# A streamed decoder layer: each weight unit stored as two column halves and moved as 256 rows of 4 KB

## The edit

The packed stream in memory gets the shape units x 2 x 128 x 1024 instead of units x 128 x 2048: for every unit first the left 1024 columns of all 128 partitions, then the right ones. The transfer of a unit reads two rows of 4 KB for each partition, 512 KB apart, and writes them side by side into the same buffer. The pieces of the first and of the last unit take their columns from the half in which they lie. Buffers, semaphores and what is done with the units stay as they are.

```diff
--- before.py
+++ after.py
@@ -365,7 +365,7 @@
             sp.dma_start(own_sb[:, :], x_own).then_inc(x_loaded, 16)
             for i in range(2):
                 c = slice(i * UNIT // 2, (i + 1) * UNIT // 2)
-                sp.dma_start(w_st[:, 0, c], w_stream[0, :, c]).then_inc(first_loaded[i], 16)
+                sp.dma_start(w_st[:, 0, c], w_stream[0, i]).then_inc(first_loaded[i], 16)
             for i in range(2):
                 k = slice(i * KT // 2, (i + 1) * KT // 2)
                 sp.dma_start(xr[:, k, :], x_rest[:, k, :]).then_inc(rest_loaded[i], 16)
@@ -377,10 +377,13 @@
                 if u >= RING:
                     sp.wait_ge(unit_done, u - RING + 1)
                 if u < U_END - 1:
-                    sp.dma_start(w_st[:, u % RING, :], w_stream[u]).then_inc(w_loaded[u % RING], 16)
+                    sp.dma_start(w_st[:, u % RING, :].rearrange("p (b n) -> p b n", b=2),
+                                 w_stream[u].rearrange("b p n -> p b n")).then_inc(w_loaded[u % RING], 16)
 
             for i, (c0, c1) in enumerate(zip(LAST_PIECES, LAST_PIECES[1:])):
-                sp.dma_start(w_st[:, (U_END - 1) % RING, c0:c1], w_stream[U_END - 1, :, c0:c1]).then_inc(last_loaded[i], 16)
+                b = c0 // (UNIT // 2)
+                at_ = slice(c0 - b * UNIT // 2, c1 - b * UNIT // 2)
+                sp.dma_start(w_st[:, (U_END - 1) % RING, c0:c1], w_stream[U_END - 1, b, :, at_]).then_inc(last_loaded[i], 16)
             for n in range(GATES - 1):
                 sp.wait_ge(result_ready, n + 1)
                 sp.dma_start(out[:, n, :], gated[:, n, :]).then_inc(stored, 16)
@@ -1138,7 +1141,7 @@
                 units.append(cut(block, UK))
         else:
             units.append(cut(w_ple[:, own], PLE_DIM // P))
-    return np.ascontiguousarray(np.stack(units))
+    return np.ascontiguousarray(np.stack(units).reshape(U_END, P, 2, UNIT // 2).transpose(0, 2, 1, 3))
 
 
 def kernel(x, p, positions, pre_norm_g, w_in, b_forget, sinks, w_o_fox, w_o_swa, w_out, post_norm_g, w_ple, w_ple_gate):
```

## The program it belongs to

```python
h = rms_norm(x, pre_norm_g[i])
proj = jnp.einsum('bsd,dn->bsn', h, w_in[i])
(q_a, k_a, v_a, z_a, f_a, q_b, k_b, v_b, z_b, g_a, g_b) = jnp.split(proj, cuts, axis=-1)
...
y_a = y_a.reshape(B, S, FOX_WIDTH) * jax.nn.silu(z_a)
y_a = jnp.einsum('bsc,cd->bsd', y_a, w_o_fox[i])
...
y_b = y_b.reshape(B, S, SWA_WIDTH) * jax.nn.silu(z_b)
y_b = jnp.einsum('bsc,cd->bsd', y_b, w_o_swa[i])

merged = jax.nn.sigmoid(g_a) * y_a + jax.nn.sigmoid(g_b) * y_b
out = jnp.einsum('bsd,de->bse', merged, w_out[i])
x = x + rms_norm(out, post_norm_g[i])

e = jnp.einsum('bsp,pd->bsd', p[i].astype(x.dtype), w_ple[i])
gate = jax.nn.sigmoid(jnp.einsum('bsd,de->bse', x, w_ple_gate[i]))
x = x + gate * e
```

## Where the time went without the edit

| what | value |
|---|---|
| time, median of 3 runs | 406.42 us |
| profiled execution | 408.78 us, span of its slowest core 406.9 us |
| spans of the 8 cores | 401.7 to 406.9 us |
| TensorE busy | 375.9 us (92%) |
| VectorE, ScalarE, GpSimd busy | 100.4, 104.8, 21.2 us |
| DMA packets, bytes, mean rate | 19464, 132.12 MB, 325 GB/s |
| main queue's share of 16 engines' span | 96.7% |
| transfers of 1024 KB from the stream | 121, 16.5 us median from issue to landing |

### Profiler output for the unedited kernel

The page is one execution under the profiler, slowest core; times in us unless marked ns, Lnnn a source line. Parts: engine busy times, 40 slices in busy tenths (PEclk is TensorE's granted clock), DMA queues, the critical chain, the costliest instruction groups (busy, mean ns, idle before and its releaser), DMA issues.

```text
span 406.9 us, 5653 instructions; the slowest of 8 cores (401.7 to 406.9 us)
## 1 busy us (share of the span) xinstructions
PE 375.9 (92%) x2328; PEld 225.5 (55%) x2328; DVE 100.4 (25%) x240; ACT 104.8 (26%) x224; POOL 21.2 (5%) x32
## 2 busy tenths in 40 slices
PE   3476999999999999999999999999999999967886
PEld 3165683755747474747657857774774444423444
DVE  3566211531341423121213130223200110000301
ACT  3821506052242314132232132132311110000211
POOL 0493100000000000000000000000000000000000
PEclk9887999999999999999899898988999999999999
DMA  7999999999999999999999999999989999999992
GB/s 207 328 336 337 345 330 339 344 333 326 348 343 335 340 346 340 339 338 330 341 337 321 324 342 338 329 322 309 318 279 297 341 342 348 340 338 341 345 340 107
DMA packets 19464, 132.12 MB, mean 325 GB/s; under 512 B 2160, under 2 KB 2800, under 8 KB 3952
## 3 DMA queue, kind: packets, MB, share of 16 engines
q1 hardware_dynamic: 19440, 131.76, 96.7%
HBM read 131.49 MB, written 0.26 MB: 324 GB/s over the span
## 4 chain that ended last, share of the span: by engine, by line
PE 75%; DMA 17%; DVE 4%; SPq 1%; ACT 1%; issue 1%; DVEq 0%
PE acc L853 37%; DMA w_st<-w_stream 17%; PE acc L857 9%; PE acc L859 8%; PE acc L858 8%; PE tp L949 6%; PE sc L971 1%; DVE w_lo L606 1%; PE sc L981 1%; PE yv L1008 1%; PE tp L1056 1%; PE tp L1090 1%; DVE causal L611 1%; PE yv L998 1%; PE sc L984 1%
## 5 line engine op out<-in xcount | busy, mean ns | idle before, releaser
L853 PE MATMUL acc<-w_st,h_own 128*64 128x512 f32 x512 | 124.7, 621 | 5.5 <-DMA w_st<-w_stream 5.5
L853 PEld LDWEIGHTS acc<-w_st,h_own 128*64 128x64 f32 x512 | 34.3, 140 | 64.7 <-issue 61.8
L857 PE MATMUL acc<-hT,w_hi 128*128 128x256 f32 x160 | 47.3, 295 | 5.6 <-DVE w_lo L606 5.6
L606 DVE TENSOR_TENSOR w_lo<-w_st,w_hi 128x512 fp32r<-128x512 f32 x72 | 45.6, 695 | 5.5 <-ACT w_hi L459 5.2
L859 PE MATMUL acc<-hT,w_lo 128*128 128x256 f32 x160 | 46.3, 289 | 0.0
L858 PE MATMUL acc<-hT,w_hi 128*128 128x256 f32 x160 | 46.2, 289 | 0.0
L949 PEld LDWEIGHTS tp<-fold,chunk 128*128 128x128 f32 x248 | 31.0, 197 | 19.9 <-issue 19.1
L459 ACT ACTIVATE w_hi<-w_st 128x512 fp32r<-128x512 f32 x72 | 39.2, 619 | 7.1 <-DMA w_st<-w_stream 7.1
L857 PEld LDWEIGHTS acc<-hT,w_hi 128*128 128x128 f32 x160 | 31.9, 200 | 12.9 <-issue 12.9
L857 PE MATMUL acc<-w_hi,hT 128*128 128x256 f32 x128 | 37.7, 294 | 0.0
L858 PE MATMUL acc<-w_lo,hT 128*128 128x256 f32 x128 | 36.9, 288 | 0.0
(11 more groups left out here) (148 smaller groups left out, 247.0 us busy)
## 6 DMA issues: line engine op xcount, KB each, us to landing
w_st<-w_stream SPq DMA_DIRECT2D x121, 1024.0 KB, 16.5
w_st<-w_stream SPq DMA_DIRECT2D x3, 512.0 KB, 8.4
xr<-x_rest SPq DMA_DIRECT2D x2, 768.0 KB, 10.9
own_sb<-x_own SPq DMA_DIRECT2D x1, 538.5 KB, 4.5
w_st<-w_stream SPq DMA_DIRECT2D x2, 256.0 KB, 26.5
small_sb<-small SPq DMA_DIRECT2D x1, 256.0 KB, 12.5
out_y<-gated SPq DMA_DIRECT2D x1, 128.0 KB, 4.6
out_y<-gated SPq DMA_DIRECT2D x2, 64.0 KB, 1.6
```

What stands on the lines that cost most here:

```text
L606: dve.tensor_tensor(w_lo[:, u % RING, piece(i)], w_st[:, u % RING, piece(i)], w_hi[:, h % PARTS, piece(i)].bitcast(F32), ALU.subtract).the ...
L853: return pe.matmul(out_[rows, :], lhs, w_st[:, u % RING, cols], start=first, stop=last)
L857: pe.matmul(out_, lhs[0], rhs[0], start=start, stop=False)
```

## Forecast, written ahead of the run

The prediction took the weight stream to bound the kernel: a rate of 343 for 340 GB/s over 375 us frees 3.3 us, of which TensorE's pace leaves 2 us, giving 404.4 us, range 397 to 412 us.

## Timing with the edit

The edit cost 1.9% of the run time.

The changed kernel takes 413.98 us (median of 6 runs, 413.73 to 415.23), the kernel before beside it 406.36 us: the ratio is 1.0186, with a 95% interval of 1.0169 to 1.0202. It is 7.6 us slower.

The account below looks back on a forecast made before the run.

Parts of the forecast that it names:

- What bounds the kernel: Weight stream from 20 us to its end: sixteen DMA engines always busy, 340 GB/s between 100 and 150 us, TensorE close behind.
- The step that failed: Weight stream: an 8 KB packet takes one engine about 385 ns; if memory sets that pace, two of 4 KB take the same.
- The evidence for the rise: 380 to 390 us, said to move many short rows, ran at 350 GB/s; 343 for 340 over 375 us frees 3.3 us.
- TensorE's part: No gaps in TensorE until 341 us; only its 14.2 us of weight waits can be given back, so 2 us counted.
- The other side: Split costs on each packet: rate falls from 340 to 333, 375 us of stream grow 7.9 us, 414 us; slower 0.28.

## Afterwards

### Why the prediction was wrong

The prediction forecast 404.4 us; the kernel took 413.98 us, 7.6 us more than the 406.36 beside it.

**The main cause: each row costs its DMA engine a fixed time, and the change doubles the rows of the weight stream.** At the median, a row of 2, 4 or 8 KB occupied its engine for 84, 159 or 309 ns, so 9 ns for the row and 75 for each 2 KB. The change adds 15,488 rows, 968 for each engine, and 968 x 9 ns is 8.7 us. The mean time that 8 KB occupied an engine, waits included, rose from 387.1 to 394.4 ns; times the 968 pieces of 8 KB that each engine moves in the whole units it is 7.1 of the 7.6 us. With four rows of 2 KB in place of one of 8 KB it was 415.1 ns, by which the stream takes 27.1 us more, and the kernel took 6.8% longer (440.42 us, beside 412.77 for the kernel before on that chip). What inside the engine takes the 9 ns is not shown, and the account holds for rows of 2 to 8 KB: joined to 16 KB, rows brought no gain in their mean time.

The Trainium skill, "DMA: Bandwidth & Descriptors", section "Why small descriptors are slow (HBM only)", says that the bus inside a DMA engine has a fixed overhead of about 3 cycles for each packet. This trace agrees that there is a fixed part; all that a row costs beside its bytes it puts at 9 ns, also at rows of 4 KB, where it is 9 of 159 ns. No run here shows how much of it is the bus.

**What bounds the kernel: right.** The prediction said that the weight stream does, with no gap in the engines. The DMA engines are busy in every long stretch before and after, and the rate from 100 to 300 us fell from 337 to 331 GB/s on core 4 (334 to 339 before, 330 to 331 after, over the eight cores), so the loss came through to the end nearly in full.

**The step that failed: "if memory sets that pace, two packets of 4 KB take the same time together".** The prediction took the 385 ns of an 8 KB row as a pace of the memory, behind which a cost of the boundary would vanish, and let the rate rise from 340 to 343 GB/s. The row records show two parts, the 309 ns that a row takes at the median and on average some 78 ns of waiting (387.1 - 309). The waiting hardly shrank when rows were split: 394.4 - 2 x 159 = 76 ns with 4 KB rows, 415.1 - 4 x 84 = 79 ns with 2 KB rows. The fixed cost is added on top of it and isn't hidden by it. The cost that was put at nothing could be read before the change: the trace of the kernel before has 384 rows of 4 KB on each core, with a median of 159 ns, and 2 x 159 - 309 is 9 ns.

**The evidence for the rise: misread.** It rested on one stretch, 380 to 390 us of core 0 at 350 GB/s, which was said to move many short rows with the first piece of the last unit. That piece was issued by then but had not begun to move: all 425 rows of the weight stream that started in those 10 us on core 0 are of 8 KB, and the first 4 KB row of the last unit starts at 394.6 us. The stretch says nothing about 4 KB rows. With all rows at 4 KB the same 10 us of the same core showed 304 GB/s and the 200 us in the middle 331.

**TensorE's part: right in kind, turned around.** It was said that TensorE lives on a stock of landed units until 341 us; that is when a transfer of the chain was issued, and TensorE, after the waits at the start, waited again from 352 us on. With the slower stream that begins at 334 us on the same core, and on core 4 at 319 us in place of 348. The waits of the light matmuls for weights grew from 14.2 to 19.4 us on core 0 and from 16.6 to 24.7 us on core 4, the slowest one after the change. The stock delayed the loss and did not absorb it: the end of the stream still had to be waited for.

**The other side: the mechanism was right, its size was luck.** The way in which the split costs on every packet was priced at 414 us with a rate of 333 GB/s, and a slower kernel was given a chance of 0.28. That is what happened, at 413.98 us. But the 333 GB/s were taken from a stretch of the kernel before, 200 to 250 us of core 0, with rows of 8 KB; they say nothing of what a row of 4 KB costs. The change itself moved 330 to 331 GB/s, and the kernel before 334 to 339 where the forecast had set 340.

**What it was not.** With 4 KB rows whose halves lie side by side (256 unused bytes behind each) the kernel took 419.54 us (a single execution), 11.4 us more than with 8 KB rows and gaps of the same total size, so the distance between the halves isn't the cause. Issues of SyncE had become longer, 1.8 for 0.33 us at the median on core 4; but on cores 1 to 3 the median was 0.37 us, and their rate was 331 GB/s like that of core 4. With at most four units on the way they took 0.37 us again, and the kernel still was 1.4% slower than before (interval 1.0 to 1.8%).

### What to carry to other kernels

Where the DMA engines have no gap, count the rows as well as the bytes. Here each further row cost its engine 7 to 11 ns, although the rows waited for other things too. Each of the 16 engines moves a 16th of the added rows, and nearly all of their cost went into the kernel's time. The cost can be read ahead of a change from the median times of a few short rows that the trace already holds. A rate over 10 us proves nothing about rows of a size until it is seen that such rows moved in it. Split rows of 8 KB only for a reason worth more. Joining them further, to 16 KB, brought nothing that these runs can show.

### What the runs showed of the hardware

Unused bytes behind each 8 KB row, 512 of them, so that rows lie 8,704 bytes apart, made the kernel before 1.0% faster (0.7 to 1.4%): 408.11 beside 412.77 us. Part of it is that the cores lie closer together, 403.6 to 407.1 us where the kernel before had 404.4 to 411.9, and the slowest core sets the time; over all cores the mean fell by 2.7 us, from 408.0 to 405.2. The row times show 385.1 ns; the kernel before had 387.1 ns in its first trace, not taken beside this run, and 968 x 2.0 ns is 1.9 us. Why the gap does this was not tried.

A row of 16 KB is one packet, and most often takes 611 ns; its mean for each 8 KB was hardly lower than that of 8 KB rows in transfers of the same size, 391.5 for 391.7 ns on cores 4 to 7. Why the fixed cost that is saved there comes back as waiting stays open.

With 256 rows for each unit, the issue of a transfer took 1.8 us at the median on core 4 and up to 8.4 us, for 0.33 us with 128 rows (on core 0 0.56 for 0.33 us). That it cost anything here isn't shown: the DMA engines had work all the while.
